# FFN additions ahead of weight splits, throwaway matmuls at the ends of a scan, and scan inputs with early decay blocks and biased exponentials

**Trace summary.** The page is one execution under the profiler, slowest core; times in us unless marked ns, Lnnn a source line. Parts: engine busy times, 40 slices in busy tenths (PEclk is TensorE's granted clock), DMA queues, the critical chain, the costliest instruction groups (busy, mean ns, idle before and its releaser), DMA issues. The chain is left out here.

```text
span 2096.5 us, 27284 instructions; the slowest of 8 cores (2080.6 to 2096.5 us)
## 1 busy us (share of the span) xinstructions
PE 1827.3 (87%) x11433; PEld 1522.3 (73%) x11433; DVE 1099.3 (52%) x1886; ACT 613.5 (29%) x953; POOL 94.3 (4%) x108
## 2 busy tenths in 40 slices
PE   4999999999999999999998889978338888886798
PEld 1588888787887888888787668876127777774576
DVE  4753434434444344453840226665875666636787
ACT  3521121110211102112431321125434444423575
POOL 0310000000000000000000000000002121100100
PEclk8999999999999999999999989998659999958899
DMA  8431121311222113211111230221000102004895
GB/s 283 133 121 59 62 81 54 107 63 69 91 76 95 62 70 96 76 61 41 41 51 41 60 111 21 80 85 58 0 0 2 48 35 82 7 1 137 314 298 194
DMA packets 60601, 176.38 MB, mean 84 GB/s; under 512 B 6176, under 2 KB 12096, under 8 KB 58048
## 3 DMA queue, kind: packets, MB, share of 16 engines
q1 hardware_dynamic: 60480, 174.64, 25.0%
HBM read 169.09 MB, written 5.54 MB: 83 GB/s over the span
## 5 line engine op out<-in xcount | busy, mean ns | idle before, releaser
L170 PE MATMUL ffn_ps<-h_lo,ffn_w_hi 128*128 128x512 f32 (+1 forms) x1184 | 418.9, 354 | 3.1 <-DVE ffn_w_lo L617 3.1
L171 PE MATMUL ffn_ps<-h_hi,ffn_w_lo 128*128 128x512 f32 (+1 forms) x1184 | 418.0, 353 | 0.0
L172 PE MATMUL ffn_ps<-h_hi,ffn_w_hi 128*128 128x512 f32 (+1 forms) x1184 | 417.6, 353 | 0.0
L170 PEld LDWEIGHTS ffn_ps<-h_lo,ffn_w_hi 128*128 128x128 f32 x1184 | 224.9, 190 | 34.2 <-DVE ffn_w_lo L617 3.4
L172 PEld LDWEIGHTS ffn_ps<-h_hi,ffn_w_hi 128*128 128x128 f32 x1184 | 224.6, 190 | 30.6
L171 PEld LDWEIGHTS ffn_ps<-h_hi,ffn_w_lo 128*128 128x128 f32 x1184 | 224.8, 190 | 30.3 <-issue 0.2
L747 DVE TENSOR_TENSOR ffn_a_whole<-ffn_a_whole,ffn_ps 128x512 f32<-128x512 f32 (+1 forms) x66 | 39.5, 599 | 351.2 <-PE ffn_ps L172 350.0
L760 DVE SCALAR_TENSOR_TENSOR first<-ffn_ps,gate,first 128x512 f32<-128x512 f32 (+1 forms) x264 | 170.6, 659 | 88.7 <-PE ffn_ps L172 88.6
L170 PE MATMUL ffn_ps<-ffn_a_lo,ffn_w_hi 128*128 128x512 f32 (+1 forms) x528 | 190.0, 360 | 20.9 <-DVE first L760 20.7
L171 PE MATMUL ffn_ps<-ffn_a_hi,ffn_w_lo 128*128 128x512 f32 (+1 forms) x528 | 189.0, 358 | 0.0
L172 PE MATMUL ffn_ps<-ffn_a_hi,ffn_w_hi 128*128 128x512 f32 (+1 forms) x528 | 188.8, 358 | 0.0
(11 more groups left out here) (398 smaller groups left out, 3185.0 us busy)
## 6 DMA issues: line engine op xcount, KB each, us to landing
ffn_raw<-in_w_ffn_dram SPq DMA_DIRECT2D x66, 512.0 KB, 4.9
ffn_squares<-in_w_ada_late_dram SPq DMA_DIRECT2D x32, 512.0 KB, 4.2
row<-in_w_ada_late_dram SPq DMA_DIRECT2D x32, 512.0 KB, 3.9
ada_ada_w<-in_w_ada_dram SPq DMA_DIRECT2D x6, 2048.0 KB, 18.4
projection_raw<-in_w_rw_dram SPq DMA_DIRECT2D x15, 512.0 KB, 5.1
first<-in_w_gu_dram SPq DMA_DIRECT2D x6, 1024.0 KB, 14.6
beta<-in_w_gu_dram SPq DMA_DIRECT2D x6, 1024.0 KB, 14.4
alpha<-in_w_gu_dram SPq DMA_DIRECT2D x5, 1024.0 KB, 10.4
```

The costliest lines, as they stand in the source:

```text
L170: pe.matmul(out, whi, alo, start=start, stop=False)
L171: pe.matmul(out, wlo, ahi, start=False, stop=False)
L172: return pe.matmul(out, whi, ahi, start=False, stop=stop)
```

**Starting point.**

| what | value |
|---|---|
| median of 3 runs | 2100.52 us (2098.01 to 2101.66) |
| the profiled execution | 2098.28 us, its span 2096.5 us |
| PE, DVE, ACT busy | 87%, 52%, 29% of the span |
| scan inputs | 1410 to 1542 us of the span |
| scan | 1542 to about 1900 us |
| own rows of the output | from about 1902 us on |
| idle of DVE before the norms' sums (scan inputs) | 10.62 us |
| idle of DVE before the first norms' scaling (scan inputs) | 4.79 us |

**Task.**

```python
x = x + 0.5 * mod_x[2] * swiglu(modulated_norm(x, ...), wg, wu, wd)     # first half step
# inputs of the scan
w_log = -softplus(-(w0 + tanh(wl) @ w_up)) - 0.5
decay = exp(-exp(w_log))                    # = exp(-KAPPA * sigmoid(z))
a     = sigmoid(a0 + al @ a_up)
kk    = kk * rsqrt(max(sum(kk * kk), 1e-12))
k_dir = k * (1 + (a - 1) * k_a)
# the scan, per head
S_t = S_{t-1} diag(w_t) - (S_{t-1} kk_t)(kk_t * a_t)^T + v_t k_t^T ;  y_t = S_t r_t
```

**Patch.** In the first SwiGLU the splits and modulation products of a round's last unit go among the additions. In the scan inputs the decay products of all four hp, with their additions and sigmoids, come early; two of hp 0's rate blocks come ahead of the transposes of the values and the rest behind the turned norms; the subtraction of the middle goes, and the exponentials, now one for each slot, take it as their bias; and `alpha` is multiplied first of three. In the scan 64 throwaway products of 128x128 f16 stand ahead of its first step, and 32 at each of six places in its last two slots.

```diff
@@ ffn_and_keys, vector
                 for u in range(units - (g == LAST)):
                     whole(g, u)
                     low(g, u)
+                    if u == units - 1:
+                        continue
                     for j in due(u):
                         split_lo(dve, PIECES * g + j)
                     for m in products(units * g + u) if g < LAST else ():
                         modulate(m)
                 if g < LAST:
+                    splits, rows = due(units - 1), products(units * (g + 1) - 1)
                     for y in range(ys):
                         add(g, y)
+                        if y in (2, 5):
+                            split_lo(dve, PIECES * g + splits[(y - 2) // 3])
+                        if y in (9, 15) and (y - 9) // 6 < len(rows):
+                            modulate(rows[(y - 9) // 6])
@@ scan_inputs
         def decayed(eng, hp):
+            eng.wait_ge(rho_ready, hp + 1)
+            eng.tensor_tensor(k.alpha[:, hp], k.alpha[:, hp], log_w[:, hp], ALU.mult).then_inc(e_used, 1)
             eng.wait_ge(e_ready, hp + 1)
             eng.tensor_tensor(k.beta[:, hp], k.beta[:, hp], e[:, hp % 2], ALU.mult).then_inc(e_used, 1)
             eng.tensor_tensor(k.kappa[:, hp], k.kappa[:, hp], e[:, hp % 2], ALU.mult).then_inc(e_used, 1)
-            eng.tensor_tensor(k.alpha[:, hp], k.alpha[:, hp], log_w[:, hp], ALU.mult).then_inc(e_used, 1)
@@ scan_inputs, scalar
-            for hp in range(2):
+            for hp in range(HP):
                 decay_sigmoid(hp)
...
-            decay_sigmoid(2)
...
-            decay_sigmoid(3)
...
-                act.activation(before[:, :, 1:], ee[:, :, 0:CH - 1], ACT.Exp, scale=-KAPPA)
+                for c in range(SLOTS):
+                    act.activation(before[:, c, 1:], ee[:, c, 0:CH - 1], ACT.Exp, bias=middle[:, 0, hp, c:c + 1], scale=-KAPPA)
                 act.activation(before[:, :, 0], small[:, 0, hp], ACT.Exp, scale=KAPPA)
-                act.activation(k.rho[:, hp], e[:, hp % 2, S_OF * CH:L].rearrange("p (d t) -> p d t", t=CH), ACT.Exp,
-                               scale=-KAPPA).then_inc(rho_ready, 1)
+                for d in range(2):
+                    last = act.activation(k.rho[:, hp, d], ee[:, S_OF + d], ACT.Exp, bias=middle[:, 0, hp, S_OF + d:S_OF + d + 1],
+                                          scale=-KAPPA)
+                last.then_inc(rho_ready, 1)
                 act.wait_ge(rho_ready, hp + 1)
-                act.activation(e[:, hp % 2], e[:, hp % 2], ACT.Exp, scale=KAPPA).then_inc(e_ready, 1)
+                for c in range(SLOTS):
+                    last = act.activation(ee[:, c], ee[:, c], ACT.Exp, bias=middle[:, 1, hp, c:c + 1], scale=KAPPA)
+                last.then_inc(e_ready, 1)
@@ scan_inputs, tensor
-                    if hp < 2:
-                        decay_block(hp, b)
+                    decay_block(hp, b)
...
             mm.then_inc(kk_sum, 1)
+            rate_blocks(0, slice(0, Z_BANKS))
...
-            rate_blocks(0)
             pe.wait_ge(vt_done, SLOTS)
             turned_norms(0)
-            decay_blocks(2)
+            rate_blocks(0, slice(Z_BANKS, None))
             rate_blocks(1)
             turned_norms(1)
-            decay_blocks(3)
@@ scan_inputs, vector
-            for hp in range(2):
+            for hp in range(HP):
                 biased(hp)
...
-                if hp < 2:
-                    biased(2 + hp)
...
-                dve.tensor_tensor(cs, cs, small[:, 0, hp].unsqueeze(2).to_broadcast([P, SLOTS, CH]), ALU.subtract).then_inc(
-                    log_ready, 1)
+                done(dve.tensor_scalar(middle[:, 0, hp], small[:, 0, hp], KAPPA, None, ALU.mult))
+                dve.tensor_scalar(middle[:, 1, hp], small[:, 0, hp], -KAPPA, None, ALU.mult).then_inc(log_ready, 1)
@@ scan, tensor
+            def idle(n):
+                for _ in range(n):
+                    pe.matmul(ps[:, C_BANK, 0:P], k.level[:, 0], k.level[:, 0], start=True, stop=True)
+
+            idle(64)
             pe.wait_ge(zeroed, ZEROED)
...
+                    if s == PRODUCTS_STEP and i == LAST:
+                        for other in PAIRS:
+                            pe.wait_ge(kr_ready[other], SLOTS)
+                        idle(32)
                     if s == TURN_STEP and 0 <= i < S_OF:
                         turns(p, i)
+                    if s == TURN_STEP and i >= S_OF:
+                        pe.wait_ge(kr_ready[p], SLOTS)
+                        idle(32)
```

More of the change, by code:

```diff
@@ L1382, in scan_inputs @@
         small = ph.sb("log_decays", [P, 3, HP, SLOTS])
+        middle = ph.sb("middles", [P, 2, HP, SLOTS])
         v_own = ph.sb("v_own", [P, HP, CH])
@@ L1492, in decay_block, with rate_blocks @@
                           stop=True).then_inc(decay_z, 1)
-            def decay_blocks(hp):
-                for b in range(NB):
-                    decay_block(hp, b)
-            def rate_blocks(hp):
-                for b, (t0, tn) in enumerate(BL):
+            def rate_blocks(hp, some=slice(None)):
+                for b, (t0, tn) in list(enumerate(BL))[some]:
                     i = NB * hp + b
```

**Effect.** Run time went down by 1.4%.

The changed kernel takes 0.9861 of the time of the kernel before (95% interval 0.9831 to 0.9891): 2071.3 us, worked out as 0.9861 x 2100.52, where 2063 us was forecast with a range of 2044 to 2082. It is 29 us faster.

The account below looks back on a forecast made before the run. Stages were taken to run one after another, PE bounding the first SwiGLU and DVE pacing the scan inputs from the norms on. Terms of -18, -9, -5 and -5 us summed to -37: 2063 us, 2044 to 2082 in 8 of 10 cases.

Parts of the forecast that it names:

- The SwiGLU: First SwiGLU, bounded by PE: with additions first, nearly all of ten waits, 20.7 us in all, goes: -18 us.
- The scan inputs: Stage ahead of the scan, DVE setting the pace from the norms on: all its terms together -9 us.
- the subtraction of 1.89 us: Scan inputs, on DVE: it goes four times, and tiny products costing about 0.7 us come in its place.
- Thirteen exponentials for one: Scan inputs, on ACT: each full exponential becomes 13 of about 0.27 us, 3.5 us for 1.58 us.
- That wait: Scan inputs: the 6.33 us wait for the first exponentials shrinks because ACT no longer waits for the late decay blocks.
- ACT's added work: Scan inputs: about 4 us more of ACT per hp, said to fit under DVE's roughly 17 us per hp.
- The delay of the norms' sums: Scan inputs, on PE: early decay blocks could hold up these sums by some us, 10 us in the bad case.
- The scan: Scan: net -5 us at the end if the clock holds, -5 us from the 64 throwaways at the start.
- the 15 us: Scan's end: about 45 us pass at clock 0.50 and at the full rate would be some 15 us shorter.
- The price: Scan's end: the 192 throwaways cost 56 ns each at full clock, up to 10.7 us, partly in PE's gaps.
- The sum: Whole kernel: all stages' gains added, -37 us, giving 2063 us.
- The way to the other side: Whole kernel: clock falls despite throwaways, norms late, half the SwiGLU's wait stays: 2105 us; slower by over 0.2% given 0.03.

**Why the prediction was nearly right, and where it was not.**

The main cause of the measured gain is the first SwiGLU: with its part of the change alone on the kernel before, the stage falls from 903.1 to 909.3 us on the eight cores to 877.1 to 878.2 us on the six undisturbed ones, 28 us, while a whole undisturbed core gains about 38 us (mean span of before 2087.9, of cores 0 to 3 after 2049.5).

- **The SwiGLU was put at 18 us and gave 28.** The mechanism was right: PE waited for the first additions because DVE made weight splits first. The size was wrong, for two reasons. Nearly all of the waits went, 19.8 of the 20.2 us on the core traced, where 18 had been allowed. And the falls of the clock went with them, for which the sum had no term: the granted clock was 0.97 to 0.98 in three stretches of 100 us, some 7 us of work, and is 1.00 now. With nine throwaway products in each wait of the kernel before, the order of DVE unchanged, the three to five falls of each core became none on four cores and one on the other four, so it is the idle PE that let the clock fall. The Trainium skill, TensorE: Matmul & The Clock Gate, section "HAM oscillation — how this bites in real kernels", tells of waits for DMA between bursts of matmuls that send PE back to the low clock, so that the next burst starts slow. The traces agree for waits on an addition, but not for each of them: of the six waits of 2.2 to 3.6 us on core 2, three came with a fall, which began within 2 us of their end. The same section reckons the loss as the time at low clock times one less the ratio of the clocks, which is how the 7 us are worked out here from the rows' means. So a PE wait of 2 to 4 us in a stage that PE bounds can cost more than its own length: here 20 us of waits, and 5 to 10 us of work lost to the clock on each core.
- **What did it in the SwiGLU** is the splits. With only the two splits moved, the wait was 0.4 us and the stage 877.1 to 878.4 us: the modulation products, 1.22 us each, fit within what four banks buy.
- **The scan inputs were put at 9 us and gave 7** (the mean of before 130.6 us, after 123.4), but not as argued. That the subtraction of 1.89 us leaves DVE four times was counted as a gain; with it put back and the exponentials whole again, the stretch behind the norms took 91.5 us, not 93.0. Thirteen exponentials for one (3.89 against 1.58 us) made DVE wait 7.93 and 2.05 us at the first hp, which ate what DVE had shed. That wait was forecast to shrink from 6.33 us; it grew, and ACT's added work did not fit under DVE's there. The gain, 103.2 us on the mean become 93.0 at a price of some 3 us ahead of it, is that of the rest of this part, the early decay blocks, the place of the rate blocks and the order of the three products, which were not told apart. The delay of the norms' sums that was feared, some us and 10 at worst, came in its mild form; PE's clock in that stretch was 1.00 where it had been 0.76.
- **The scan was put at 10 us, 5 at each end, and gave 3.6 on the mean core**, 367.6 us become 364.0. At the end the clock held as forecast, but the 15 us that it was to give were read from a core on which it lay at 0.50 for 48 us. It did so on three cores; on the five others it lay there for 14 to 24 us. From the first Newton step to the own rows the cores of before took 326.1 to 336.6 us, and all take 329.4 now: 7 us less than the slowest took, 3 us more than the quickest. At the start the clock rose to 1.00 and fell again within some us, as PE had 1.27 us of work in the 5 behind: 35.6 us on three of four cores, against 34.0 without any throwaways and 33.7 to 36.4 before. Nor is the 3.6 us the throwaways' doing: with all of them taken out, the changed kernel's scan took 360.5 us on every core. In the old kernel they brought the eight cores to 361.6 to 364.9 us, where four executions without them gave 359.8 to 373.0 and means of 361.6 to 367.6. The price was within the up to 10.7 us that had been allowed; the step that failed is that the fall of one core was taken for that of all.
- **The sum** of 37 us was near what an undisturbed core gains, 38 us, by luck: 10 us too little in the SwiGLU against 6 too much in the scan and 2 in its inputs. The kernel gained 29, since its time is that of the slowest of eight cores. In the three executions behind the ratio the slowest core spanned 2064.2 to 2074.9 us at a mean granted clock of 0.940 to 0.942, where the undisturbed cores traced took 2045.9 to 2053.3 us at 0.951 to 0.954; so that core had lost clock. In which stage is not known, as these executions left no trace (with the SwiGLU's part alone on the kernel before, two such cores took 18 to 21 us longer in the first SwiGLU than core 0), and that this makes up the whole 9 us is argued.
- **The way to the other side** that was named, the clock falling in spite of the throwaways and a late norms' sum, did not come. Its terms as given (half of the SwiGLU's 18, 10 us on the scan inputs' 9, 21 for the throwaways) would have made some 2108 us with the start's 5, and 2113 without, rather than 2105.

**What to carry to other kernels.**

Where PE bounds a stage and waits for an engine that does something else first, put the work that frees PE's banks ahead and spread the rest behind; only what exceeds the free banks' time costs anything, and the wait costs its own length and at times the clock behind it. Splitting one long instruction of a less busy engine to spare the busiest one is to be reckoned at the place where the busiest waits for the other. Throwaway matmuls have a price at once and an uncertain return: try them again, and try them away, after each other change to the schedule. Look at every core, and at more than one execution, before a fall of the clock on one of them is counted as a gain to be had on all.

**What the runs showed of the hardware.**

- The clock fell in a stretch in which PE counted as busy for 22.74 of 23 us (mean 0.76), while the norms' products of 2 columns ran; in the changed kernel, with decay products among them, it stayed at 1.00 (23.00 of 23 us).
- When the clock falls at the end of the scan, the length differs among cores that run the same instructions: 14 us at 0.50 on core 0 and 48 us on cores 4, 5 and 7, and 326.1 and 336.6 us between the first Newton step and the first split of the own rows. In the changed kernel without throwaways it was 14 us on all eight cores, and they took 326.5 us to within 0.2.
- 64 throwaways raised the clock ahead of the scan (mean 0.72 in the 5 us in which they ran, 0.97 in the next 5) and it was at 0.50 in the 5 us after that; without them it stayed at 0.50 throughout this time.
- Of PE's ten waits in the first SwiGLU on core 2 of the kernel before, none of the four of 0.6 us or less came with a fall of the clock to 0.50, and three of the six of 2.2 to 3.6 us did.
